# Routing of a hybrid decoder trunk: the exponential's table is loaded behind the square root, and layer two turns x into its accumulators

**Profiler page.** One profiled execution on the slowest core, in us unless ns is written; L12 is line 12 of the kernel. 1 busy time (PEld: TensorE's weight loads), 2 busy tenths in 40 slices (PEclk: granted clock), 3 DMA queues, 4 the chain that ended last, 5 costly groups with the idle time before them and its releaser, 6 DMA issues.

```text
span 1157.3 us, 25416 instructions
## 1 busy us (share of the span) xinstructions
PE 870.3 (75%) x10392; PEld 549.2 (47%) x10393; DVE 354.0 (31%) x838; ACT 262.2 (23%) x500; POOL 6.8 (1%) x16
## 2 busy tenths in 40 slices
PE   9999987776766666666678998877666666666665
PEld 8988964433333333333358896444333333333332
DVE  6899741211111111111137774121111111111112
ACT  6656531110001000000035744111000000000002
POOL 0000000000000000000000000000000000000000
PEclk9999999999889898989899999999988989998999
DMA  9744689999999999999998298999999999999996
GB/s 339 268 163 167 244 341 420 426 428 425 428 430 428 428 429 429 428 427 430 427 403 309 92 415 349 422 426 426 425 430 428 429 430 428 428 429 429 427 428 255
DMA packets 46579, 443.05 MB, mean 383 GB/s; under 512 B 4032, under 2 KB 5504, under 8 KB 20800
## 3 DMA queue, kind: packets, MB, share of 16 engines
q1 hardware_dynamic: 46256, 441.53, 91.8%
q10 hardware_dynamic: 144, 0.52, 0.1%
q0 software_dynamic: 128, 0.26, 0.1%
HBM read 441.25 MB, written 1.05 MB: 382 GB/s over the span
## 4 chain that ended last, share of the span: by engine, by line
DMA 54%; PE 33%; DVE 5%; ACT 4%; issue 3%; SPq 1%; DVEq 0%; ACTq 0%
DMA up_pairs<-in_moe_w_dram 47%; PE low_banks L1183 11%; DMA weights<-in_moe_w_dram 7%; PE sums_of_x L750 3%; PE low_banks L1199 3%; PE sums_of_x L752 3%; PE sums_of_x L751 3%; PE low_banks L1157 2%; PE low_banks L750 1%; PE low_banks L751 1%; PE low_banks L752 1%; DVE w_lo L1634 1%; PE low_banks L952 1%; PE sums_of_x L1210 1%; PE sums_of_x L1213 1%
## 5 line engine op out<-in xcount | busy, mean ns | idle before, releaser
L1183 PE MATMUL low_banks<-up_pairs,gates 128*32 128x256 f32 x4096 | 283.3, 438 | 128.4 <-DMA up_pairs<-in_moe_w_dram 118.8
L1183 PEld LDWEIGHTS low_banks<-up_pairs,gates 128*32 128x32 f32 x4096 | 143.3, 125 | 252.8 <-DMA up_pairs<-in_moe_w_dram 129.7
L1199 PE MATMUL low_banks<-weights,gates 128*32 128x256 f32 x2048 | 124.2, 382 | 85.4 <-DVE gates L2052 42.8
L2050 DVE TENSOR_TENSOR gates<-gates,low_banks 128x128 f32<-128x128 f32 x64 | 18.4, 287 | 411.1 <-ACT gates L1245 411.1
L1199 PEld LDWEIGHTS low_banks<-weights,gates 128*32 128x32 f32 x2048 | 64.3, 109 | 145.4 <-issue 81.2
L1245 ACT ACTIVATE gates<-low_banks 128x128 f32<-128x128 f32 x64 | 17.7, 277 | 427.7 <-PE low_banks L1183 427.7
L2045 DVE TENSOR_TENSOR gates<-low_banks,vecs 128x256 f32<-128x256 f32 x64 | 27.2, 424 | 257.6 <-PE low_banks L1166 257.6
L1157 PE MATMUL low_banks<-tok,gates 128*32 128x256 f32 x1024 | 68.5, 385 | 12.5 <-issue 8.8
L1634 DVE TENSOR_TENSOR w_lo<-weights,w_hi 128x2048 fp32r<-128x2048 f32 x28 | 64.0, 2287 | 20.3 <-ACT w_hi L1306 20.1
L1470 ACT COPY gates<-low_banks 128x256 f32<-128x256 f32 x64 | 23.8, 372 | 191.4 <-PE low_banks L1199 191.4
L1464 ACT COPY gates<-low_banks 128x256 f32<-128x256 f32 x64 | 23.8, 372 | 158.0 <-PE low_banks L1157 158.0
(11 more groups left out here) (298 smaller groups left out, 1132.9 us busy)
## 6 DMA issues: line engine op xcount, KB each, us to landing
up_pairs<-in_moe_w_dram SPq DMA_DIRECT2D x122, 2048.0 KB, 33.9
weights<-in_moe_w_dram SPq DMA_DIRECT2D x62, 2048.0 KB, 40.1
up_pairs<-in_moe_w_dram SPq DMA_DIRECT2D x12, 1024.0 KB, 31.8
weights<-in_even_w_in_dram SPq DMA_DIRECT2D x5, 2048.0 KB, 11.2
weights<-in_odd_w_in_dram SPq DMA_DIRECT2D x4, 2048.0 KB, 20.6
weights<-in_moe_w_dram SPq DMA_DIRECT2D x4, 1024.0 KB, 39.0
weights<-in_even_w_in_dram SPq DMA_DIRECT2D x3, 1024.0 KB, 10.8
weights<-in_even_w_out_dram SPq DMA_DIRECT2D x1, 2048.0 KB, 8.1
```

The lines of the kernel that those rows point to most:

```text
L1183: ins = pe.matmul(bank[2][PASS * j:PASS * (j + 1), 0:T], got_T[:, k % 2, k // 2, :], up[:, k, :, j * P:(j + 1) * P], start=(k == 0), stop= ...
L1199: ins = pe.matmul(bank[3][PASS * q:PASS * (q + 1), T:2 * T], hid_T[:, c, :], down[:, c, q * T:(q + 1) * T], start=(c == 0), stop=(c == Q - 1),
```

**Starting point.**

- time, median of 3 runs: 1164.35 us (1162.38 to 1164.51)
- the profiled execution's span: 1157.3 us
- PE busy: 870.3 us (75%)
- DVE busy: 354.0 us (31%)
- ACT busy: 262.2 us (23%)
- the chain that ended last, by engine: DMA 54%; PE 33%; DVE 5%; ACT 4%; issue 3%
- HBM read: 441.25 MB, 382 GB/s over the span
- mean granted TensorE clock: 0.945

**Task.**

```python
x = x + mix                                   # 256 tokens x 1024
x = x + hier_moe(rms_norm(x, norm_ffn[l]), ...)
...
def hier_moe(h, w_group, b_group, w_expert, b_expert, w1, w3, w2):
    g_logits = (xt @ w_group).astype(jnp.float32) + b_group
    g_prob = jax.nn.softmax(g_logits, axis=-1)
    g_idx = jnp.argmax(g_logits, axis=-1)
    e_logits = ((xt @ w_expert).astype(jnp.float32) + b_expert).reshape(-1, MOE_GROUPS, MOE_EXPERTS_PER_GROUP)
    e_sel = jnp.take_along_axis(e_logits, g_idx[:, None, None], axis=1)[:, 0]
    top_v, top_i = lax.top_k(e_sel, MOE_TOPK)
    top_w = jax.nn.softmax(top_v, axis=-1)
...
    def expert_step(acc, p):
        hid = jax.nn.silu(xt @ w1e) * (xt @ w3e)
        return acc + ge[:, None].astype(xt.dtype) * (hid @ w2e), None
```

**Change tried.** In both layers ScalarE computes one exponential of a zero straight behind the square root, and the four copies to tok are split: two ahead of the exponentials of the routing, two behind. In layer one TensorE puts x into two accumulator banks ahead of the ranks and two behind, and the matmuls on zeros (keep_warm) ahead of the first expert are gone. In layer two the turning is done by matmuls with the identity straight into the accumulator banks, from which ScalarE copies to tok, so that the separate sums are gone; the banks of the projection and the routing are placed anew, and keep_warm stays, ahead of the wait for the copies.

```diff
@@ -59,8 +59,9 @@
 
 
 GROUPS = ((0, 0), (1, 0), (0, 1), (1, 1))
-OUT_BANKS = ((0, 2, 4, 5), (4, 6, 5, 7))
-TURN_BANKS = ((6, 7, 1, 3), (0, 1, 2, 3))
+OUT_BANKS = ((0, 2, 4, 5), (4, 5, 6, 7))
+TURN_BANKS = (6, 7, 1, 3)
+ROUTE_BANKS = ((0, 2, 4), (0, 1, 2))
 X_BANK = 4
 ROW_BANK = 7
 LAG = 2
@@ -845,17 +846,24 @@
             def finish_out(l, i):
 
                 w = vec("w_route", l * KC * ROUTE, (l + 1) * KC * ROUTE).rearrange("p (k g) -> p k g", k=KC)
-                logits, turned_logits = (bank[OUT_BANKS[l][g]] for g in range(2))
+                logits, turned_logits = (bank[ROUTE_BANKS[l][g]] for g in range(2))
 
                 def group(g):
                     out_pair(l, i, g, False, True).then_inc(mix_ready.sem, 1)
 
-                def turn(t):
+                def turn(t, js=range(4)):
                     a, h = GROUPS[t]
                     pe.wait_ge(*x_added.at(l, 2 * h + 2))
-                    for j in range(4):
-                        ins = pe.transpose(bank[TURN_BANKS[l][t]][:, j * P:(j + 1) * P], act_T[:, 4 * h + j, a * P:(a + 1) * P], ident)
-                    ins.then_inc(x_turned.sem, 1)
+                    for j in js:
+                        k = 4 * h + j
+                        if l == 0:
+                            ins = pe.transpose(bank[TURN_BANKS[t]][:, j * P:(j + 1) * P], act_T[:, k, a * P:(a + 1) * P], ident)
+                        else:
+                            at = a * T + k % 2 * P
+                            ins = pe.matmul(bank[X_BANK + k // 2][:, at:at + P], act_T[:, k, a * P:(a + 1) * P], ident,
+                                            start=(a == 0 and k % 2 == 0), stop=True, skip_group_check=True)
+                    if js[-1] == 3:
+                        ins.then_inc(x_turned.sem, 1)
 
                 def logits_of(g):
                     pe.wait_ge(*x_added.at(l, g + 1))
@@ -873,13 +881,15 @@
                 group(3)
                 logits_of(2)
                 logits_of(3).then_inc(logits_ready.sem, 1)
-                turn(0)
-                norms_of_tokens(2 * l + 1, OUT_BANKS[l][2])
+                turn(0, range(4 if l == 0 else 2))
+                norms_of_tokens(2 * l + 1, ROUTE_BANKS[l][2])
                 pe.wait_ge(*logits_kept.at(l, 1))
                 for a in range(TT):
                     ins = pe.transpose(turned_logits[:, a * 64:a * 64 + ROUTE], logits_T[:, a * P:(a + 1) * P],
                                        ident[0:ROUTE, 0:ROUTE])
                 ins.then_inc(logits_turned.sem, 1)
+                if l == 1:
+                    turn(0, range(2, 4))
                 for t in (1, 2, 3):
                     turn(t)
 
@@ -1110,18 +1120,13 @@
             def route(l):
 
                 def begin_sums(b):
-
                     for k in (2 * (b - X_BANK), 2 * (b - X_BANK) + 1):
-                        if l == 0:
-                            pe.matmul(chunk_in_bank(k), ident, act_T[:, k, :], start=(k % 2 == 0), stop=True, skip_group_check=True)
-                        else:
-                            for a in range(TT):
-                                at = a * T + k % 2 * P
-                                pe.matmul(bank[b][:, at:at + P], act_T[:, k, a * P:(a + 1) * P], ident,
-                                          start=(k % 2 == 0 and a == 0), stop=True, skip_group_check=True)
-
-                begin_sums((5, 7)[l])
-                pe.wait_ge(*x_kept.at(l, 1))
+                        pe.matmul(chunk_in_bank(k), ident, act_T[:, k, :], start=(k % 2 == 0), stop=True, skip_group_check=True)
+
+                if l == 0:
+                    begin_sums(5)
+                    pe.wait_ge(*mean_set.at(1, 1))
+                    begin_sums(4)
                 pe.wait_ge(*chosen_set.at(l, 1))
                 pe.wait_ge(consts_loaded, 16)
                 pe.matmul(bank[0][:, 0:NE], const("before"), chosen[:, 0, :], start=True, stop=True)
@@ -1129,17 +1134,17 @@
                 pe.matmul(bank[0][:, NE:2 * NE], const("ones"), chosen[:, 0, :], start=False, stop=True)
                 pe.matmul(bank[0][:, 64:64 + NE], const("ones"), chosen[:, 0, :], start=True, stop=False)
                 pe.matmul(bank[0][:, 64:64 + NE], const("ones"), chosen[:, 1, :], start=False, stop=True).then_inc(ranks_ready.sem, 1)
-                pe.wait_ge(*mean_set.at(2 * l + 1, 1))
-                pe.wait_ge(*logits_kept.at(l, 1))
-                pe.wait_ge(*rows_kept.at(l, 2))
-                pe.wait_ge(*x_kept.at(l, 2))
-                for b in ((4, 6, 7), (5, 4, 6))[l]:
-                    begin_sums(b)
+                if l == 0:
+                    pe.wait_ge(*x_kept.at(0, 2))
+                    begin_sums(6)
+                    begin_sums(7)
 
             def experts(l):
                 def start():
+                    if l == 1:
+                        pe.wait_ge(*mean_set.at(3, 1))
+                        keep_warm(4, 2)
                     pe.wait_ge(*x_kept.at(l, 4))
-                    keep_warm(4, 2)
                     pe.wait_ge(*routed.at(l, 2))
 
                 def expert(e, like, turn, passes):
@@ -1284,10 +1289,19 @@
                     act.wait_ge(*x_added.at(l, g + 1))
                     f(pair_of(squares, g), pair_of(act_T, g), ACT.Square).then_inc(squared.sem, 1)
                 norm_root(2 * l + 1)
-                for t, (a, h) in enumerate(GROUPS):
-                    act.wait_ge(*x_turned.at(l, t + 1))
-                    act.copy(tok[:, a, :].rearrange("p (k c) -> p c k", k=KC)[:, 64 * h:64 * h + 64, :],
-                             bank[TURN_BANKS[l][t]][:, :].rearrange("p (c k) -> p c k", k=KC)).then_inc(x_kept.sem, 1)
+                act.activation(spare[:, 1:2], zeros[:, 0:1], ACT.Exp)
+
+            def keep_tokens(l, h):
+
+                for a in range(TT):
+                    t = 2 * h + a
+                    act.wait_ge(*x_turned.at(l, t + 1 if l == 0 else 2 * h + 2))
+                    if l == 0:
+                        act.copy(tok[:, a, :].rearrange("p (k c) -> p c k", k=KC)[:, 64 * h:64 * h + 64, :],
+                                 bank[TURN_BANKS[t]][:, :].rearrange("p (c k) -> p c k", k=KC)).then_inc(x_kept.sem, 1)
+                    else:
+                        act.copy(tok[:, a, :].rearrange("p (k h q c) -> p h q c k", k=KC, h=2, q=2)[:, h],
+                                 x_half(h)[:, a].rearrange("p q (c k) -> p q c k", k=KC)).then_inc(x_kept.sem, 1)
 
             def y_scale(l, b, at_bank, w):
 
@@ -1452,10 +1466,12 @@
                 round_step(1, 14)
 
             def route(l):
+                keep_tokens(l, 0)
                 act.wait_ge(*group_gap.at(l, 1))
                 f(r_small[:, :, 2, :], r_small[:, :, 1, :], ACT.Exp).then_inc(group_exped.sem, 1)
                 act.wait_ge(*top_gap.at(l, 1))
                 f(r_wide[:, 1], r_wide[:, 0], ACT.Exp).then_inc(top_exped.sem, 1)
+                keep_tokens(l, 1)
 
             def experts(l):
                 def expert(e, like, turn, passes):
@@ -1651,8 +1667,8 @@
                 link(add_chunk(6))
                 add_chunk(7).then_inc(squares_added.sem, 1)
                 dve.wait_ge(*logits_ready.at(l, 1))
-                dve.tensor_copy(logits_T, bank[OUT_BANKS[l][0]][0:ROUTE, 0:T]).then_inc(logits_kept.sem, 1)
-                tokens_mean(s, OUT_BANKS[l][2])
+                dve.tensor_copy(logits_T, bank[ROUTE_BANKS[l][0]][0:ROUTE, 0:T]).then_inc(logits_kept.sem, 1)
+                tokens_mean(s, ROUTE_BANKS[l][2])
                 dve.wait_ge(*rooted.at(2 * l + 1, 1))
                 dve.reciprocal(scale[:, :], root[:, :]).then_inc(scale_set.sem, 1)
 
@@ -1991,7 +2007,7 @@
                 dve.wait_ge(*scale_set.at(l, 1))
                 dve.wait_ge(consts_loaded, 16)
                 for a in range(TT):
-                    stt(r_rows[:, a, 0:ROUTE], bank[OUT_BANKS[l][1]][:, a * 64:a * 64 + ROUTE], scale[:, a:a + 1],
+                    stt(r_rows[:, a, 0:ROUTE], bank[ROUTE_BANKS[l][1]][:, a * 64:a * 64 + ROUTE], scale[:, a:a + 1],
                         vec("b_route", l * ROUTE, (l + 1) * ROUTE), ALU.mult, ALU.add).then_inc(rows_kept.sem, 1)
                 dve.wait_ge(vector_step, steps[0])
                 dve.wait_ge(*rows_kept.at(l, 2))
```

**After the run.** Run time stayed within half a per cent, down by 0.29%.

The changed kernel takes 1157.28 us, the median of 10 runs (1155.16 to 1159.52). The kernel before, run beside it, takes 1160.20 us, the median of 10 runs (1158.89 to 1164.51). The ratio is 0.9971, with a 95% interval of 0.9957 to 0.9985: faster by 0.29%, or 3.4 us with the ratio and 2.9 us between the medians. The profiled spans are 1157.3 us before and 1155.0 us after.

A forecast was written before the change was run, and what follows sets the result against it. Small VectorE and ScalarE steps set the pace between mixer and first expert, the weight stream later in each layer. Gains of 2 x 1.45 = 2.9 us gave 1161.4 us, range 1159.8 to 1163.4.

The forecast's parts named there:

- sum of 2 x 1.45 us: Routing of both layers: a gain of 1.3 to 1.6 us a layer, taken as 1.45 each, 2.9 us together.
- Exponentials 1.6 to 1.7 us earlier: ScalarE in each layer's routing: exponentials come some 1.6 to 1.7 us earlier, just inside VectorE's idle time of 1.77 and 1.79 us.
- Two copies saved and a load that only changes its place: ScalarE behind the root: two copies (1.92 us) leave the path, less about 0.2 for an activation; one 1.28 us load stays.
- TensorE's queue: Layer two's routing: turning matmuls serving as first sums empty this queue, but only behind the same wait for the picks.
- The two late copies holding the gather by some tenths: End of routing: the other two copies end near when routing is done and may hold the gather by some tenths.
- copies twice as slow: Layer two: copies read across two banks take twice as long, holding the gather about 2.5 us; time about 1165.3 us.
- The weight stream follows: Around the first expert's pass: 2.6 us of stream stand empty, and an earlier pass shortens that hole by its whole gain.

**Why the size of the gain was met and the time was not.**

**The main cause.** The routing ends in two chains that have to meet ahead of the first gather: VectorE's picks (the rows that mark an expert's tokens), which wait for ScalarE's exponentials, and TensorE's own queue of ranks, sums of x (x put into the accumulator banks) and matmuls on zeros. The first gather is the matmul that collects the first expert's tokens. Before, the two chains ended together: the gather had 0.22 us of idle time in front of it in layer one and none in layer two. The change shortens both, and the first gather starts 1.63 us (layer one) and 1.69 us (layer two) earlier after the square root; the time falls by 2.9 us between the medians, ratio 0.9971. Neither half does it: with ScalarE's new order alone (early load, two copies behind the exponentials) the ratio to the kernel before was 0.9999 (0.9987 to 1.0012), with TensorE's new order alone (sums of x ahead of the ranks or made by the turning matmuls) 1.0018 (1.0006 to 1.0031), and with TensorE's new order and matmuls on zeros in the gaps that it leaves, 0.9996 (0.9982 to 1.0009).

**The time, wrong by its starting point.** The prediction was 1161.4 us with 1159.8 to 1163.4 as range, and 1157.28 us was measured. The step that failed is the subtraction from 1164.35 us, the median of three runs of the kernel before. Those three were high: with seven more its median was 1160.20 us, and in 29 runs of a later comparison 1161.34 us, spread over 1156.78 to 1164.35 us. The gain itself was put at 2.9 us, and 2.9 us came between the medians of 10; by the interval of the ratio it lies between 1.7 and 5.0 us. A range around one absolute time had to hold the scatter of the starting median as well, and it held only the doubt about the gain. That the gain itself was met is partly luck: its sum of 2 x 1.45 us was taken from VectorE's chain and the stream alone, and two of its steps, on TensorE's queue and on the stream, did not hold, as the next paragraphs show.

**Exponentials 1.6 to 1.7 us earlier, right.** In layer one they ended 5.43 us after the root before and 3.71 us after the change, 1.72 us less, and VectorE's idle time of 1.77 us was gone; in layer two it was 5.44 and 3.71 us. The changed kernel does the copies between the load and the exponentials with no second load. The Trainium skill, page "ScalarE: Activation LUTs", section "Table sets: the hidden batching unit", says that cheap functions such as copy are in every set; the trace agrees here, as two copies of 1.91 us together stand between two exponentials without a load. A load of 1.28 us does stand ahead of the first copy of each layer's experts (161.78 and 710.70 us in the changed kernel); these rows do not say what for, and it lies in ScalarE's wait for the gather.

**Two copies saved and a load that only changes its place, right in layer one, incomplete in layer two.** The exponentials need a table load of 1.28 us; the change puts it straight behind the square root, and moves two of the four copies to tok behind the exponentials. The prediction put the saving at the two copies less one small activation, in both layers alike. In layer one that holds, and the early load by itself is worth nothing: without it the first gather stayed at 7.06 us after the root. In layer two the early load is worth 1.37 us, since the first copy waits 1.38 us for turned blocks and the load of 1.28 us fits into that wait. That wait is new: in the changed layer two the turned blocks of both token halves share a bank, so the first copy waits for two groups of turning matmuls and not one. The prediction did not look for it. With the load late, TensorE's gap ahead of the gather of layer two also grew from 1.00 to 2.38 us, and the granted clock fell to 0.50 behind it. With the table late in both layers the kernel took 1160.97 us, 0.9997 of the kernel before.

**TensorE's queue, wrong.** The prediction said that layer two's lighter queue leaves TensorE behind the same wait for the picks, so that it brings nothing. It was needed. With ScalarE's new order alone the picks of layer two started 6.23 us after the root, as in the changed kernel, and the gather still stood behind 24 matmuls of sums and 8 on zeros, at 10.11 us against 8.48 us before; 1.63 us of that were a fall of the clock in this one profile. In layer one only 0.30 us of the 1.63 us was left. So of the 1.45 us a layer in the prediction's sum, ScalarE's part alone brought 0.30 us at the gather of layer one and none in layer two. The row to read was the gather's own: in the kernel before it had no idle time in front of it in layer two and 0.22 us in layer one, so TensorE was as late as VectorE. In the changed kernel it waits 0.34 and 1.00 us for the picks.

**The two late copies holding the gather by some tenths, wrong, and copies twice as slow, a fear that did not come true.** The two copies behind the exponentials ended at 161.03 and 710.18 us, ahead of the picks at 162.00 and 710.88 us, and the gather's idle time is put down to the picks. So the gather came 1.63 and 1.69 us earlier, where 1.3 to 1.6 us a layer were taken for it. Two copies out of the accumulator banks took 1.92 us, as the others do.

**The weight stream follows, right in the sum and not in the step.** The first reload came 1.64 and 1.68 us earlier, 3.3 us together, near the measured 2.9 to 3.4 us. With eight more copies on ScalarE the gather came 8.51 us later in each layer, the reloads 22.65 us later in sum, and the time rose by 19.4 us, so most of a long delay passes to the end. But the prediction's step was that the hole in the stream behind the first expert's pass shrinks by the whole gain, and the profiles don't show that. A full stream is 429 GB/s here (155 to 165 us in the kernel before). In layer one the two stretches of 5 us from 165 us on lacked (93 + 134) x 5 / 429 = 2.65 us of stream before and (80 + 96) x 5 / 429 = 2.05 us after, 0.6 us less for a reload 1.64 us earlier. In layer two the two from 715 us on lacked (101 + 129) x 5 / 429 = 2.7 us before and (83 + 36) x 5 / 429 = 1.4 us after, 1.3 us less for 1.68 us. Nor does the reload set the time one for one: with TensorE's new order alone the reloads came 5.5 us later in sum and the time rose by 2.1 us; with ScalarE's new order alone they came 1.3 us later, with TensorE's new order and its gaps filled 1.5 us later, and neither time rose measurably.

In the profiled executions the changed kernel's reload of layer one is 1.9 us earlier in the span, and at the end of that layer's experts, where VectorE makes the next layer's act_hi, it is only 0.55 us ahead (599.35 against 599.90 us). The next mixer then differs both ways: behind its start the granted clock fell to 0.50 in the kernel before (604 to 606 us) and stayed at 1.00 in the changed one, and later the same 16 matmuls took 5.10 us before and 6.35 us after. It leaves the changed kernel 0.75 us ahead at the square root of layer two, and 2.3 us ahead at the end. How much of each layer's gain the stream takes, and why the rest is not taken, stays open with one profile of each kernel.

**What to carry to other kernels.**

Where two chains meet, look at the idle time in front of the instruction in which they meet: if it is near zero, both are late, and shortening one brings little or nothing. An order that saves time on one engine can pay by opening a gap on TensorE, so check the granted clock of the next stage before and after. Predict a gain and its own range, and then add the scatter of the starting time, above all when that is the median of three.

**What the runs showed of the hardware.**

A granted clock of 1.00 is 2.4 GHz, one of 0.50 is 1.2 GHz. All five gaps of TensorE of 2.00 us or more ahead of a first gather (2.00, 2.38, 4.18, 8.86 and 9.52 us) went with a fall of the granted clock to 0.50, inside the gap or just behind it, which lasted through most of the way from gather to reload; that way rose from 4.5 us to between 6.5 and 7.3 us. Behind gaps of 0.34 and 1.00 us (the changed kernel) the clock stayed at 1.00. With matmuls on zeros in the gaps of 2.00 and 4.18 us it stayed at 1.00 and the way was 4.51 us again. The Trainium skill, page "TensorE: Matmul & The Clock Gate", section "Part 1: The HAM clock gate (the "warmup" mystery)", says that the gate showed only a half and a full rate; the rows agree, as the values between them (0.79 and 0.64 in stretches of 2 us with TensorE's new order alone) stand only in stretches in which the clock changes.

The length of the gap does not settle it alone. With ScalarE's new order alone the clock fell to 0.50 from about 709.2 us on, 1.5 us behind the end of a gap of only 1.28 us, and 24 matmuls took 4.55 us instead of 2.92 us; the kernel before kept 1.00 behind the same gap. A gap of 1.93 us stands at the start of the second mixer in every profile: in the kernel before the clock fell to 0.50 some 1.5 us behind its end (from about 603.3 us on), in the changed kernel it stayed at 1.00. Why it fell in these cases and not in the others was not found.

The matmuls on zeros thus have a use: in the run with the filled gaps they kept the clock. In layer one the changed kernel does without them, as its sums of x fill TensorE's wait up to 0.34 us. What they are worth in the kernel before, where the gather of layer two stood right behind them, no run shows.
